# Key/query chains and prompt heads interleaved, filling calls in the routing, bias calls ahead of the tokens

### Which function is being tuned?

```python
def decoder_layer(x_prompt, x_sample, ...):               # 256 prompt and 64 sample tokens, width 1024, f32
    xn = rmsnorm(x, norm_mix)
    a, gt, q_lat, kv_lat, k_rope = split(xn @ w_in)
    conv = silu(layernorm(causal_depthwise_conv(a * sigmoid(gt), width=31)))
    q = qk_norm(rope(rmsnorm(q_lat) @ w_uq))               # 8 heads of 64 + 32
    k, v = latent_keys_values(rmsnorm(kv_lat), k_rope)      # keys normed per head
    attn = softmax(q k / sqrt(96)) v                       # prompt: causal over 256 keys;
                                                           # samples: 8 sequences of 8 tokens over
                                                           # 1024 paged keys and their own 8
    h = x + concat(rmsnorm(conv), rmsnorm(attn)) @ w_out
    t = rmsnorm(h, norm_ffn)
    logits = t @ w_router + b_router                        # 32 experts, the top 4 of each token
    gates, experts = softmax_over_top4(logits)
    gu = t @ w_gate_up[e] + b_gate_up[e]
    y = ((clip(up) + 1) * gate * sigmoid(1.702 * gate)) @ w_down[e] + b_down[e]
    return h + sum(gates * y), kv_latent, k_rope, conv_state
```

### Which lines change?

- Keys and queries: the square is split from the root on ScalarE and the sum from the scaling on VectorE; for the last chunk the key's root and scaling go ahead of the query's. TensorE transposes the sample rows ahead of the last group of heads, and waits for keys or for queries alone.
- Prompt heads: the scores of heads 0, 1 and 2, the transposes of 0 and 1 and the output of 0 go in between the steps of the last sample sequence, on all three engines; the loop then begins at head 3. The views of pr, pT, row_out and row_out2 move to places that are free by then.
- Filling calls: TensorE runs products whose result nobody reads, three before the first wait for the routing's mask, four after its fifth hand-over, and three before the wait for the table.
- Bias calls: the four calls that add the gate/up bias wait for their own mask alone (a semaphore "mine"), and the wait for the gathered tokens stands behind them.

```diff
@@ -655,10 +657,20 @@
             mm(PS[2][0:NS, :], krn[:], qrT[:], False, True).then_inc(S("s_new"), 1)
             kv_up(2)
+            def sample_rows_T():
+                pe.wait_ge(S("v_done"), 2)
+                for c in range(CC):
+                    tr(PS[1][0:W - 1, 128 * c:128 * c + 128], glu[:, c, SEQ:SEQ + W - 1])
+                for c in range(CC):
+                    last = tr(PS[0][0:NS, 128 * c:128 * c + 128], gpk[:, c, :])
+                last.then_inc(S("rows_T"), 1)
             for i in range(4):
                 c, src = ((0, kt), (0, qt), (1, kt), (1, qt))[i]
-                pe.wait_ge(S("k_done"), 2 + c)
-                pe.wait_ge(S("q_done"), 2 + c)
+                pe.wait_ge(S(("k_done", "q_done")[i % 2]), 2 + c)
+                if i == 3:
+                    sample_rows_T()
                 if i == 0:
                     pe.wait_ge(S("snew"), 1)
...
@@ -785,8 +785,18 @@
                 mm(PS[4 + h % 2][:, 128:256], pT[h % 2][:, 1, :], vt[:, 0, v], True, False)
                 mm(PS[4 + h % 2][:, 128:256], pT[h % 2][:, 2, :], vt[:, 1, v], False, True).then_inc(S("p_out"), 1)
+            p_scores(0)
+            p_scores(1)
+            part_max(7)
+            part_spread(7)
             pe.wait_ge(S("s_half"), 2 * DEC_B)
             pe.wait_ge(S("sq"), PAGES * DEC_B)
+            p_trans(0)
+            part_out(7, 1)
+            p_scores(2)
+            p_trans(1)
+            part_outT(7)
+            p_out(0)
             pe.wait_ge(S("conv_done"), 1)
...
@@ -802,21 +812,20 @@
                 for j in range(CC):
                     last = tr(bank[:, 128 * j:128 * j + n], src[0:n, c, 128 * j:128 * j + 128], n)
                 last.then_inc(S("mix_T"), 1)
-            for h in range(H + 2):
+            for h in range(3, H + 2):
                 if h < H:
                     p_scores(h)
-                if 1 <= h <= H:
+                if h <= H:
                     p_trans(h - 1)
-                if h >= 2:
-                    p_out(h - 2)
-                if h == 2:
-                    pe.wait_ge(S("ln"), 2)
+                if h == 3:
+                    pe.wait_ge(S("ln"), 3)
                     for hh in range(H):
                         for l in range(2):
                             last = mm(PS[7][0:NS, DV * hh:DV * hh + DV], ocT[:, l, 64 * hh:64 * hh + 64],
                                       wv[:, l, DV * hh:DV * hh + DV], l == 0, l == 1)
                     last.then_inc(S("attn_s"), 1)
+                p_out(h - 2)
...
@@ -890,11 +899,17 @@
             h_T(2)
             logits(2).then_inc(S("route_mm"), 1)
+            def keep_busy(bank, calls):
+                for _ in range(calls):
+                    mm(PS[bank][:, 0:384], ident, causal3, True, True)
             pe.wait_ge(S("lgT"), 1)
             for c in range(NC):
                 last = tr(PS[3][:, 32 * c:32 * c + 32], lgT[:, 128 * c:128 * c + 128], 32)
             last.then_inc(S("route_mm"), 1)
+            keep_busy(7, 3)
             pe.wait_ge(S("routed"), 1)
             for c in range(NC):
                 last = mm(PS[1][0:NE, 0:128], M[:, c, :], ones, c == 0, c == NC - 1)
...
@@ -919,6 +934,7 @@
             pe.wait_ge(S("routed"), 5)
+            keep_busy(7, 4)
             pe.wait_ge(S("routed"), 6)
             mm(PS[6][0:1, 384:512], ones[:, 0:1], wide[2], True, True)
             for c in range(NC):
@@ -961,7 +977,7 @@
             def gate_up(i, t, e, few, odd):
                 n = 2 * i + t
                 if t == 0:
-                    pe.wait_ge(S("xg"), i + 1)
+                    pe.wait_ge(S("mine"), i + 1)
                 pe.wait_ge(S("gu_ev"), n + 1)
                 if t == 1:
                     pe.wait_ge(S("y_add"), 5 * i + 5)
@@ -976,6 +992,9 @@
                         row = 32 * (q // 2)
                         mm(outs_[q], mine[row:row + NE, t, 0:m],
                            bias[row:row + NE, 512 * (q % 2):512 * (q % 2) + 512], True, False)
+                    if t == 0:
+                        pe.wait_ge(S("xg"), i + 1)
                     def rows(k, is_odd):
                         if k < 6 and k % 2 == 0 and is_odd:
@@ -1042,6 +1061,7 @@
                 with pe.If(few > 0):
                     rows(True)
+            keep_busy(0, 3)
             pe.wait_ge(S("moe_zero"), 3)
             pe.wait_ge(S("odd_in"), 16)
...
@@ -1179,16 +1207,22 @@
             act.wait_ge(S("wk_T"), 1)
             for j in range(2):
                 copy(wkT[:, 2 * j:2 * j + 2, :], PS[2 + j][:, :].rearrange("p (a b) -> p a b", a=2)).then_inc(S("wkT"), 1)
+            q_square(0)
             q_root(0)
             gate_exp(2)
+            k_square(0)
             k_root(0)
             q_copy(1)
+            q_square(1)
             q_root(1)
             gate_exp(3)
+            k_square(1)
             k_root(1)
             q_copy(2)
+            k_square(2)
+            q_square(2)
+            k_root(2)
             q_root(2)
-            k_root(2)
             act.wait_ge(S("rows_T"), 1)
             copy(row_out[:], PS[0][0:NS, :])
...
@@ -1257,13 +1290,18 @@
             def row_squares(src, c, n, at):
                 act.activation(scr[0:n, DC * c:DC * c + DC], src[0:n, c, :], ACT.Square, accum_out=ss[0:n, at + c:at + c + 1])
+            p_exp(0)
+            p_exp(1)
+            probs(7, 1)
+            p_T(0)
+            p_T(1)
+            p_exp(2)
             act.wait_ge(S("mv"), 1)
             root(rs[:, 3:6], mv[:, :, 1], 1.0).then_inc(S("root"), 1)
-            for h in range(H + 1):
+            for h in range(3, H + 1):
                 if h < H:
                     p_exp(h)
-                if h >= 1:
-                    p_T(h - 1)
+                p_T(h - 1)
                 if h in (4, 5, 6):
...
@@ -1514,9 +1557,10 @@
                r8[0:NS, 2, :].unsqueeze(1).unsqueeze(3).broadcast_to([NS, 8, 8, 8]), ALU.mult).then_inc(S("snew"), 1)
             k_norm(1)
             q_rotate(2)
+            k_sums(2)
+            q_sums(2)
+            k_norm(2)
             q_norm(2)
-            k_sums(2)
-            k_norm(2)
             for b in range(8):
                 c, hb, dst = b // 4, b % 2, (kT, qT)[b // 2 % 2]
...
@@ -1650,16 +1679,32 @@
                     last = ts(attn_t[:, c, DV * h:DV * h + DV], o[:, 128 * c:128 * c + DV], rsm[:, h % 2, c:c + 1])
                 dve.drain()
                 dve.engine_nop().then_inc(S("p_o"), 1)
-            for h in range(H + 2):
+            maxima(7, 1)
+            p_scores(0)
+            diagonal(7)
+            p_scores(1)
+            subtract(7, 1)
+            p_scores(2)
+            take_halves(7)
+            keep(7)
+            for c in range(NC):
+                dve.wait_ge(S("conv_T"), c + 1)
+                dve.drain()
+                dve.bn_stats(st6[:], PS[(6, 7, 5)[c]][:, :])
+                dve.drain()
+                last = dve.bn_aggr(mv[:, c, :], st6[:])
+            last.then_inc(S("mv"), 1)
+            p_rows(0)
+            for h in range(3, H + 2):
                 if h < H:
                     p_scores(h)
-                if h == 0:
+                if h == 3:
                     dve.wait_ge(S("root"), 2)
                     for c in range(NC):
                         ts(conv_t[:, c, :], PS[(6, 7, 5)[c]][:, :], mv[:, c, 0:1], rs[:, 3 + c:4 + c], ALU.subtract, ALU.mult).then_inc(S("ln"), 1)
-                if h >= 2:
-                    p_rows(h - 2)
+                p_rows(h - 2)
                 if h == 3:
                     dve.wait_ge(S("attn_s"), 1)
...
@@ -1841,7 +1886,8 @@
             def take_tokens(v):
                 for t in range(2):
-                    ts(mine[0:2 * NE, t, :], ones[0:2 * NE, 0:SLOTS], owner[0:2 * NE, bass.ds(2 * v + t - 2, 1)])
+                    last = ts(mine[0:2 * NE, t, :], ones[0:2 * NE, 0:SLOTS], owner[0:2 * NE, bass.ds(2 * v + t - 2, 1)])
+                last.then_inc(S("mine"), 1)
                 dve.wait_ge(S("gathered"), v)
                 for j in range(2):
                     tt(xg[:, 4 * j:4 * j + 4, :], PS[5 + j][:, :].rearrange("p (a b) -> p a b", a=4),
@@ -1875,8 +1921,8 @@
                         dve.engine_nop().then_inc(S("y_done"), 1)
             select(0)
+            dve.engine_nop().then_inc(S("gu_ev"), 1)
             take_tokens(1)
-            dve.engine_nop().then_inc(S("gu_ev"), 1)
             select_gates(0)
             n_iter = dve.value_load(tab[0:1, 0:1], min_val=NE // 2, max_val=MAX_ITER)
             with dve.Fori(0, n_iter) as i:
```

More of the change, by code:

```diff
@@ L117, in decoder_layer @@
         sqs = view(take(2 * 768), 2, 768)
+        R_QS = take(0)
         qsn = view(take(512), 512)
@@ L126, in decoder_layer @@
         sqk = [view(R_U + 1024 + 512 * i, 512) for i in range(2)]
-        pr = [view(R_U + 384 * i, 3, 128) for i in range(2)]
-        pT = [view(R_U + 768 + 384 * i, 3, 128) for i in range(2)]
+        pr = [view(R_QS + 384 * i, 3, 128) for i in range(2)]
```

(25 more changed lines are left out.)

### Where does the old version spend its time?

How to read it: one execution, slowest core, us unless ns; L and a number is a source line. 1 busy time by engine, 2 the same in 40 slices (tenths; PEclk the granted TensorE clock), 3 DMA queues, 4 the chain that set the end, 5 groups by cost and what they waited for, 6 DMA issues and landing times.

```text
span 1440.4 us, 21169 instructions
## 1 busy us (share of the span) xinstructions
PE 1267.2 (88%) x6899; PEld 584.0 (41%) x6900; DVE 497.1 (35%) x1076; ACT 234.0 (16%) x527; POOL 40.3 (3%) x68
## 2 busy tenths in 40 slices
PE   5997999997796898778989997688979999999997
PEld 3664666664545243123233432123333344232442
DVE  2245978775424232231132222122221313111323
ACT  1122333332500011000111101001010011100101
POOL 2002000000201000000000000000000000000000
PEclk9999999998997999889999998879999999999999
DMA  9005111210164789999999999999999999999954
GB/s 310 33 20 179 29 38 33 66 33 15 71 280 186 318 358 419 416 417 418 419 419 416 417 419 419 419 416 417 419 419 418 417 417 419 418 419 417 420 222 188
DMA packets 100093, 431.82 MB, mean 300 GB/s; under 512 B 20666, under 2 KB 29173, under 8 KB 67284
## 3 DMA queue, kind: packets, MB, share of 16 engines
q1 hardware_dynamic: 98654, 429.35, 74.2%
q0 software_dynamic: 784, 1.46, 0.3%
q10 hardware_dynamic: 622, 0.59, 0.1%
HBM read 429.51 MB, written 2.23 MB: 300 GB/s over the span
## 4 chain that ended last, share of the span: by engine, by line
PE 54%; DMA 23%; SPq 11%; DVE 5%; issue 3%; ACT 2%; DVEq 2%; ACTq 0%
PE bank L526 51%; DMA arena<-in_w_gate_up_dram 22%; SPq L344 10%; PE bank L529 4%; DVE arena L1330 2%; SPq L374 1%; ACT arena L1093 1%; DVEq L1611 1%; DMA arena<-in_x_sample_dram 1%; DVE arena L1333 0%; DVE m L1539 0%; DVE s L1581 0%; DVE arena L1574 0%; DVE arena L1523 0%; DVEq L1538 0%
## 5 line engine op out<-in xcount | busy, mean ns | idle before, releaser
L526 PE MATMUL bank<-arena 128*64 128x512 f32 (+9 forms) x6126 | 1174.3, 538 | 113.7 <-DMA arena<-in_w_gate_up_dram 69.8
L526 PEld LDWEIGHTS bank<-arena 128*64 128x64 f32 (+5 forms) x6126 | 502.2, 150 | 747.2 <-issue 538.3
L1333 DVE TENSOR_SCALAR arena<-bank 128x512 f32<-128x512 f32 (+3 forms) x94 | 63.0, 671 | 671.7 <-PE bank L526 662.2
L1093 ACT ACTIVATE arena<-bank 128x384 f32<-128x384 f32 (+3 forms) x246 | 114.6, 486 | 391.7 <-PE bank L526 216.9
L529 PE MATMUL bank<-cst,arena 128*128 128x128 f32 (+4 forms) x593 | 94.0, 287 | 37.2 <-DVE arena L1333 15.9
L1299 ACT ACTIVATE arena<-arena 128x512 f32<-128x512 f32 x36 | 22.7, 630 | 554.0 <-DVE arena L1333 554.0
L529 PEld LDWEIGHTS bank<-cst,arena 128*128 128x128 f32 (+4 forms) x593 | 68.2, 146 | 79.5 <-issue 53.7
L1330 DVE TENSOR_TENSOR arena<-arena,bank 128x512 f32<-128x512 f32 (+1 forms) x108 | 67.1, 677 | 11.9 <-PE bank L526 11.7
L1581 DVE TENSOR_REDUCE s<-arena 128x8 f32<-128x512 f32 x64 | 43.9, 686 | 44.5 <-ACT arena L1224 40.4
L1574 DVE SCALAR_TENSOR_TENSOR arena<-arena,cw 128x256 f32<-128x256 f32 x128 | 58.3, 495 | 1.8 <-issue 1.4
L1224 ACT ACTIVATE arena<-bank 128x512 f32<-128x512 f32 x64 | 38.2, 597 | 90.3 <-PE bank L526 90.3
(11 more groups left out here) (175 smaller groups left out, 276.7 us busy)
## 6 DMA issues: line engine op xcount, KB each, us to landing
arena<-in_w_gate_up_dram SPq DMA_DIRECT2D x96, 2048.0 KB, 21.2
arena<-in_w_down_dram SPq DMA_DIRECT2D x128, 1024.0 KB, 22.8
arena<-in_w_gate_up_dram SPq DMA_DIRECT2D x64, 1024.0 KB, 24.5
arena<-in_cache_kv_latent_dram SPq DMA_DIRECT2D x64, 128.0 KB, 2.0
arena<-in_w_in_dram SPq DMA_DIRECT2D x2, 2048.0 KB, 17.0
arena<-in_w_out_dram SPq DMA_DIRECT2D x1, 4096.0 KB, 13.3
arena<-in_w_in_dram SPq DMA_DIRECT2D x2, 1344.0 KB, 13.5
arena<-in_w_uq_dram SPq DMA_DIRECT2D x1, 1152.0 KB, 7.7
```

The costliest lines, as they stand in the source:

```text
L526: return pe.matmul(out, lhsT, rhs, start=a, stop=b)
L1093: return act.activation(out, in_, ACT.Copy)
L1333: return dve.tensor_scalar(out, a, s1, s2, op0, op1) if s2 is not None else dve.tensor_scalar(out, a, s1, None, op0)
```

### How long did it take before?

| | before |
|---|---|
| time, median of 3 runs | 1443.86 us (1443.52 to 1445.05) |
| the profiled execution's own time | 1442.22 us |
| its span | 1440.4 us |
| mean granted TensorE clock | 0.953 of full |
| PE busy | 1267.2 us (88%) |
| DVE busy | 497.1 us (35%) |
| ACT busy | 234.0 us (16%) |
| HBM read | 429.51 MB |
| DMA, 600 to 700 us | 418 GB/s |

### What was predicted before the run?

The routing and the stretches ahead of it were taken to set the end, with experts streaming weights at 417 to 419 GB/s. Savings of 3 + 1 + 3 + 1.5 = 8.5 us gave 1435.4 us, range 1431.0 to 1441.5.

### What happened to the run time?

About level: a run takes 0.42% less time than it did.

| | before | after |
|---|---|---|
| time, median of 5 runs each | 1443.86 us (1443.48 to 1445.29) | 1437.72 us (1436.89 to 1440.05) |
| ratio after / before | | 0.9958, 95% interval 0.9947 to 0.9969 |
| the profiled execution's own time | 1442.22 us | 1439.21 us |
| its span | 1440.4 us | 1437.4 us |
| mean granted TensorE clock | 0.953 | 0.957 |

A forecast was written before the change was run, and what follows sets the result against it.

The forecast's parts named there:

- the keys and queries: Key/query chains: key ahead of query and sample rows transposed ahead of the last heads, together 3 us saved.
- the prompt heads: Prompt heads: three heads started inside the last sample sequence, 1 us saved, since the halves come about 4 us later.
- the filling calls: Routing: fillers raise TensorE's clock for the work behind the pauses, counted as 3 us saved.
- the bias calls: Bias calls placed in the 1.6 us between gather and first use, 1.5 us saved.
- the 5.5 that a full clock would give: Routing: group of 4.74 us to about 2.4, group of 7.27 to about 5.5, transposes and products 1.4 less.
- The price feared for the four in the middle: Routing, the other side: four fillers at half clock take 6.5 us in a 3 us pause, costing 3.5 us.
- 2 us from the chain: Key/query waits, some 7.5 us in all: key ahead, its root beside the query's sum, about 2 us saved.
- 1 us from transposing the sample rows ahead of the last heads: Keys and queries: transposing the sample rows earlier takes away most of the 1.22 us of issue.
- three loop periods: Prompt heads: the saving not expected from three heads started early; the loop's period stays 3.5 us.
- The time saved ahead of the experts reached the end: Expert stage: it can't start before the table, so time saved ahead carries to the end nearly one for one.

### Why was the prediction partly right?

The forecast was 8.5 us, made up of 3 at the keys and queries, 1 in the prompt heads, 3 from the filling calls and 1.5 from the bias calls. Measured were 6.1 us (1443.86 to 1437.72, ratio 0.9958, interval 0.9947 to 0.9969). The direction and the time were within what was forecast; one term failed outright (the bias calls), one was too large (keys and queries), and one was not found (the prompt heads).

**The main cause is the filling calls.** These are ten products whose result nobody reads, put into TensorE's pauses in the routing. Alone on the kernel before they brought 3.0 us by the ratio (1440.92 against 1443.46, ratio 0.9979, interval 0.9971 to 0.9988), and with them left out of the kernel after only 1.3 us of the gain was left (ratio 0.9991, interval 0.9982 to 1.0000). They work through the granted clock: the gather of the first tokens stood at 0.55 in the middle and took 7.27 us, and at 1.00 it takes 5.62; the group of products ahead of the table, counted from the routing's first copy, ends 1.6 us sooner. The term was drawn up as 3 us of the 5.5 that a full clock would give, and that size held. From the routing's first copy to the first expert product the pair of traces shows 3.46 us less (0.2 of it is the bias calls' place), and the stretch took 27.3 to 28.3 us in four kernels with all the fillers against 30.6 to 31.3 in three without. The price feared for the four in the middle, 6.5 us at half clock in a pause of 3, did not come: they took 3.65 us and put the group behind them off by 0.5. What was not foreseen is how the calls depend on each other. With the last three left out the other seven brought nothing that the runs resolve (1444.27 against 1443.46, ratio 0.9997, interval 0.9987 to 1.0008; though two of twelve executions, 1438.5 and 1438.7 us, were as fast as with all ten). In the trace the middle four had lifted the clock, the next pause let it fall again, and a second fall came inside the first expert item, which took 21.31 us for 19.61. The first three calls could not be seen to help: in the pair of traces the stretch from the first copy to the transposes at 448 us took 9.22 us in both, and the clock stood at 0.50 behind it in both. They put the clock's fall off from 442 us to 446, in a stretch that VectorE sets. They weren't tried by themselves.

The Trainium skill, page "TensorE: Matmul & The Clock Gate", section "HAM oscillation — how this bites in real kernels", says that a wait which idles TensorE for long enough leaves the work behind it at the lower clock, again and again where such waits recur. The traces agree: in every kernel the clock was at 0.50 behind at least one of the routing's pauses, and it was at 1.00 through the whole gather only where calls filled the pause ahead of it.

**The bias calls: the step that failed.** The forecast took the 1.6 us between the end of the gather and the first expert product as a wait for the tokens, which four bias calls could fill. Freed from that wait, the first bias call still started 1.50 us behind the gather (1.67 before), and the bias part alone made 1444.64 us of 1444.47 (ratio 1.0009, interval 1.0000 to 1.0019). In that time TensorE waited for nothing that the profile shows. The loop's start and the register loads of the item stand in its program there; that they take the 1.5 us is likely and was not tested. The trace of the kernel before names VectorE as what ended the idle time, and that was true for its last 0.2 us only.

**Keys and queries: right, too large.** Forecast were 2 us from the chain, with the key's root and scaling ahead of the query's, and 1 us from transposing the sample rows ahead of the last heads. From the last input product to the first page's transposes the two traces show 18.33 and 16.63 us, and over four kernels each 18.5 and 16.7 on average: 1.8 us. The chain itself was cut by 2.4 us (the head copies start 9.8 us after the last input product, not 12.2). But the heads' transposes, now with those of the sample rows among them, run at a clock of 0.50 and take 5.34 us as one block, and VectorE's copies wait for them; so the second part gave 0.6 us back where 1 us was expected. No run has this part alone. The kernel with the heads put back has it beside the fillers and the bias calls, and its ratio (0.9959) is 0.0020 below that of the fillers alone (0.9979): some 2.9 us, an estimate from two runs on two chips that can be 2 us off either way.

**Prompt heads: no gain found.** The scores of three heads were moved in among the steps of the last sample sequence. Forecast was 1 us in place of three loop periods, since head 2's maxima on VectorE would delay the sample output by about 4 us, and head 3's exponential with it. The delay is real, and smaller: counted from the last sample square the output was copied at 16.10 us (14.61 in the same program without the fillers), before at 12.61, so 2.0 to 3.5 us later. In the trace after, the last sample output was ready at 348.85 us and copied at 351.80, with VectorE idle for 7.93 us before head 2's maxima. With head 2's scores and maxima moved behind it the copy came at 13.19, 1.4 to 2.9 us sooner. The gain of 1 us was not found: from the last sample square to the first issue of expert weights the trace after has 52.59 us, the same program with the fillers left out 50.93, and with head 2 moved behind 50.21, against 49.75 to 51.17 in five kernels with the heads in one loop. With the heads put back in one loop the whole kernel took the same time (1437.71 us, ratio 0.9959; with the change 0.9958). Three heads' worth of work was taken out of the loop, and as much was added ahead of it, because head 3 can't start its exponential until head 1's output is scaled, which waits for the layer norm and the samples' product behind it. In the trace after, that product and head 1's output took 4.62 us from 363.36 us on, and head 3's exponential followed at 368.92. TensorE's program has the samples' product ahead of head 1's output; no run turns these two round. TensorE also runs slower there: its clock was 0.55 to 0.58 from 24 to 30 us behind the last sample square in all three interleaved traces and 1.00 in the five others. What that costs wasn't isolated.

**The time saved ahead of the experts reached the end**, as forecast: the lead was 3.6 us at the first expert product and 3.0 us at the end in the pair of traces, and 2.8 and 2.4 us with the fillers alone.

**What stays open.** Alone the fillers brought 3.0 us, and without them the kernel after gained 1.3 us; together 4.3, not 6.1. The intervals (1.2 to 1.6 us either way) can hold that difference. A part of it may be the clock: a stretch moved in time meets the clock's falls elsewhere, as the prompt-head stretch did (52.59 and 50.93 us for one program). That wasn't isolated. Nor is it known what parts the executions of one kernel: with head 2 moved behind, four took 1433.9 to 1436.1 us and two 1439.8 and 1440.4.

### What carries over to other kernels?

Where small calls alternate with pauses ahead of a dense stage, look at the granted clock inside the pauses and in the work behind them: a few calls of no use, placed to reach right up to the next real work, bought 3 us here, and in ten of twelve executions they bought nothing that shows once the last pause of the row was left open. Before a wait is moved, look whether a second one ends just before it: the idle time of a row names only the last, and here 1.5 of the 1.67 us stayed when the named wait was gone. Work pulled ahead of a chain must not stand in an engine's program in front of a step of that chain: head 2's maxima held a copy for 1.4 to 2.9 us that the layer norm and head 3 waited for.

### What did the runs show of the hardware?

- The clock's falls move between runs of one and the same instructions. From the last sample square to the first issue of expert weights the interleaved order took 52.59 us in one kernel and 50.93 in another that has the same program up to there. The heads in one loop took 50.96, 51.11, 51.17 and 51.06 us in four kernels with one program up to there, whose clock was 0.94 to 0.97 in the first 6 us. A fifth, with the changed keys and queries ahead, took 49.75, with the clock at 0.78 in the first 6 us and at 1.00 instead of 0.92 in 18 to 24 us. The page "TensorE: Matmul & The Clock Gate" of the Trainium skill, section "What's actually happening", says that the monitor behind the clock runs freely and does not start with the kernel, so the moment of a change differs from run to run. The two interleaved traces agree with that; the four of the loop, alike within 0.21 us, show no such spread.
- A fall can come after the pause that seems to cause it: without the last three filling calls TensorE paused from 466.98 to 468.65 us, and the clock was at 1.00 from 464 to 468 us, at 0.93 from 468 to 470 and at 0.50 from 470 to 472, with TensorE busy in all of the last of these; the first expert item lost 1.7 us by it.
- Filling calls run at the clock they find. The four in the middle began at 0.50 and took 3.65 us, where four at 0.81 us would take 3.2. They put the group behind them off by 0.5 us, and that group then ran at 1.00: counted from the routing's first copy the two groups and the fillers ended at 18.21 us, before, without fillers, at 19.85.
